# Chunked attention values computed channel by token in column groups, and a 20th place for expert weights in the constants' memory

## The edit

Branch B's softmax weights are divided by their sum on VectorE before they are turned. In every second slot both heads of a pair are then multiplied with their values: the values (128 keys x 64 channels) are the stationary operand, the turned weights (256 or 128 tokens) move, and the heads write partitions 0 to 63 and 64 to 127 of one bank, with their matmuls alternating. The result is channel x token, so its transposes and the copy to the buffer before them are gone for B. The turned weights of the even head get a second buffer.

The two small weights of the input gates and of the router lie behind the constants; this memory, without the identity and three columns, is the new ring place, loaded after the router's selection. The ring has 20 places. The constants' first load shrinks from 643 to 131 columns, the rest comes with the second load.

```diff
 
 CONST = {}
 _at = 0
-for _name, _width in (("ident", 128), ("ones", 128), ("tri", 128), ("strict", 128), ("blocks", 128), ("eps", 1), ("slot", 1), ("slot_general", 1),
+for _name, _width in (("ident", 128), ("eps", 1), ("slot", 1), ("slot_general", 1), ("ones", 128), ("tri", 128), ("strict", 128), ("blocks", 128),
                       ("mask_chunk", 256), ("mask_tri", 256), ("iota", PAIRS), ("t5hot", 384)):
     CONST[_name] = (_at, _at + _width)
     _at += _width
 CONST_WIDTH = _at
 KEPT = CONST["t5hot"][0]
+PASSING = CONST["ones"][0]
 
 
 def constants():
...
         mid = sb("mid", [P, 2 * KD * SEQ + 3 * 4 * SEQ + 1024])
-        cst = sb("cst", [P, KEPT])
+        cst = sb("cst", [P, PASSING + CHUNK_FLOATS])
...
         bc_small = sb("bc_small", [P, 8 + 4 + EXPERTS])
-        w_if = sb("w_if", [P, KD, 8])
-        w_rt = sb("w_rt", [P, KD, GROUPS + EXPERTS])
+        w_if = cst[:, KEPT:KEPT + KD * 8].rearrange("p (k n) -> p k n", k=KD)
+        w_rt = cst[:, KEPT + KD * 8:KEPT + KD * (8 + GROUPS + EXPERTS)].rearrange("p (k n) -> p k n", k=KD)
...
         S2 = [work[:, 2816 + 384 * n:3200 + 384 * n] for n in range(2)]
-        PT = [work[:, 3584:3968]]
+        PT = [work[:, 3584:3968], work[:, 2816:3200]]
         hx = [work[:, 3968 + 256 * n:4224 + 256 * n].rearrange("p (t c) -> p t c", t=TT) for n in range(2)]
...
                 + places(stream, 8448, 1) + places(mid, CHUNK_FLOATS, 2) + places(gates, 0, 3) + places(stream, 0, 2)
-                + places(early, 3 * CHUNK_FLOATS, 2) + places(mid, 3 * CHUNK_FLOATS, 1) + places(mid, 0, 1))
+                + places(early, 3 * CHUNK_FLOATS, 2) + places(mid, 3 * CHUNK_FLOATS, 1) + places(cst, PASSING, 1) + places(mid, 0, 1))
...
 
+        def turned_weights(u):
+
+            return PT[1 if UNITS[u][0] == "B" and u % 2 == 0 else 0]
+
         def freed(i):
...
 
         def load_rest(sp):
 
-            rest_from = CONST["mask_chunk"][0]
+            rest_from = PASSING
             sp.dma_start(t5hot, consts[:, KEPT:]).then_inc(lead_in, 16)
             sp.dma_start(t5[:, :], t5_bias).then_inc(lead_in, 16)
...
-            sp.dma_start(cst[:, rest_from:], consts[:, rest_from:KEPT]).then_inc(lead_in, 16)
+            sp.dma_start(cst[:, rest_from:KEPT], consts[:, rest_from:KEPT]).then_inc(lead_in, 16)
...
-                        sp.wait_ge(hx_ready, NU)
+                        sp.wait_ge(hx_ready, len(normed))
...
                     load_chunk(sp, j)
                 sp.wait_ge(lg_done, 2)
                 load_chunk(sp, 17)
+                sp.wait_ge(sel_ready, 2)
+                load_chunk(sp, 18)
 
                 sp.wait_ge(ga_done, TT * KD // 2)
-                load_chunk(sp, 18)
+                load_chunk(sp, 19)
 
...
                 act.dma_start(small[NORM1:NORM1 + 8, :], norm1_g.rearrange("l (c p) -> (l c) p", p=P)).then_inc(norm1_in, 16)
-                first_part = CONST["mask_chunk"][0]
-                act.dma_start(cst[:, 0:first_part], consts[:, 0:first_part]).then_inc(const_in, 16)
+                act.dma_start(cst[:, 0:PASSING], consts[:, 0:PASSING]).then_inc(const_in, 16)
...
                         if u >= 1:
-                            act.wait_ge(pv_done, u)
-                        act.copy(PT[0], turn_ps[:, 0:384]).then_inc(pt_ready, 1)
+                            act.wait_ge(pv_done, u - u % 2 if UNITS[u][0] == "B" else u)
+                        act.copy(turned_weights(u), turn_ps[:, 0:384]).then_inc(pt_ready, 1)
 
...
                     u = unit_in_slot(i, 3)
                     if u is not None and u in turned:
                         br, h = UNITS[u]
-                        ch = h // 2 if br == "B" else h
-                        act.wait_ge(xt_done, turned.index(u) + 1)
-                        act.copy(branchT[:, BR[br], ch, :], outT_ps[:, 0:SEQ]).then_inc(branch_ready, 1)
+                        if br == "B":
+                            act.wait_ge(pv_done, u + 1)
+                            act.copy(branchT[:, BR[br], h // 2, :], value_ps[:, 0:SEQ]).then_inc(branch_ready, 1)
+                        else:
+                            act.wait_ge(xt_done, turned.index(u) + 1)
+                            act.copy(branchT[:, BR[br], h, :], outT_ps[:, 0:SEQ]).then_inc(branch_ready, 1)
...
 
                     u = unit_in_slot(i, 2)
-                    if u is not None:
+                    if u is not None and u in normed:
                         br, h = UNITS[u]
                         q, z = u % 2, u % 3
                         dve.wait_ge(pv_done, u + 1)
-                        nx = turned.index(u) if u in turned else turned.index(u + 1)
-                        if nx >= 2:
-                            dve.wait_ge(xt_done, nx - 1)
-                        H = hx[nx % 2]
-                        if br == "B":
-                            for t in range(TT):
-                                ins = dve.tensor_scalar(H[:, t, 64 * (h % 2):64 * (h % 2) + 64], value_ps[:, 64 * t:64 * t + 64],
-                                                        rc[z][:, t:t + 1], None, ALU.mult)
-                                if t:
-                                    ins.then_inc(hx_ready, 1)
-                                else:
-                                    ins.then_inc(v_step, 1)
-                                    steps += 1
-                                    dve.wait_ge(v_step, steps)
...
+                            steps += 1
+                            dve.wait_ge(v_step, steps)
+                        for t in range(TT):
+                            sc_ap = (rr if br == "A" else rsu)[z][:, t:t + 1]
+                            g_ap = out_gate[:, t, P * h:P * h + P] if br == "A" else gc08
+                            ins = dve.scalar_tensor_tensor(out=H[:, t, :], in0=value_ps[:, P * t:P * t + P], scalar=sc_ap, in1=g_ap,
+                                                           op0=ALU.mult, op1=ALU.mult)
...
                             if br == "B":
-                                dve.reciprocal(rc[z][:, 0:2], sm[z][:, 0:2]).then_inc(p_ready, 1)
+                                dve.reciprocal(rc[z][:, 0:2], sm[z][:, 0:2]).then_inc(v_step, 1)
+                                steps += 1
+                                dve.wait_ge(v_step, steps)
+                                dve.tensor_scalar(S1[q][:, 0:128], S1[q][:, 0:128], rc[z][:, 0:1], None, ALU.mult).then_inc(v_step, 1)
+                                steps += 1
+                                dve.tensor_scalar(S1[q][:, 128:384], S1[q][:, 128:384], rc[z][:, 1:2], None,
+                                                  ALU.mult).then_inc(p_ready, 1)
                             else:
...
-                    if u is not None:
+                    if u is not None and UNITS[u][0] != "B":
                         br, h = UNITS[u]
                         pe.wait_ge(pt_ready, u + 1)
                         if u >= 1:
                             pe.wait_ge(hx_ready, u)
-                        name, dv = dict(A=("av", 128), B=("bv", 64), C=("cv", 128))[br]
+                        name, dv = dict(A=("av", 128), C=("cv", 128))[br]
                         if h == 0:
                             wait_values(pe, name)
                         v = vals[:, VAL[name], :, dv * h:dv * h + dv]
                         pe.matmul(value_ps[:, 0:dv], PT[0][:, 0:128], v[:, 0, :], start=True, stop=True)
                         pe.matmul(value_ps[:, dv:2 * dv], PT[0][:, 128:256], v[:, 0, :], start=True, stop=False)
                         pe.matmul(value_ps[:, dv:2 * dv], PT[0][:, 256:384], v[:, 1, :], start=False, stop=True).then_inc(pv_done, 1)
+                    elif u is not None and u % 2:
+
+                        h = UNITS[u][1] - 1
+                        pe.wait_ge(pt_ready, u + 1)
+                        if h == 0:
+                            pe.wait_ge(hx_ready, len(normed))
+                            wait_values(pe, "bv")
+                        else:
+                            pe.wait_ge(branch_ready, turned.index(u))
+                        for keys_of, at in ((0, 0), (1, 128)):
+                            for j in range(2):
+                                v = vals[:, VAL["bv"], keys_of, B_DH * (h + j):B_DH * (h + j) + B_DH]
+                                ins = pe.matmul(value_ps[B_DH * j:B_DH * j + B_DH, at:SEQ], v, turned_weights(u - 1 + j)[:, 2 * at:2 * at + SEQ - at],
+                                                start=(keys_of == 0), stop=(keys_of == 1))
+                                if keys_of:
+                                    ins.then_inc(pv_done, 1)
                     u = unit_in_slot(i, 3)
-                    if u is not None and u in turned:
-                        nx = turned.index(u)
+                    if u is not None and u in normed:
                         pe.wait_ge(hx_ready, u + 1)
-                        if nx >= 1:
-                            pe.wait_ge(branch_ready, nx)
```

(19 more changed lines are left out.)

## What the kernel has to compute

```python
def one_chunk(c):
    ...
    s = jnp.einsum('blhd,bkhd->bhlk', qc, kc).astype(jnp.float32) * scale + bias
    s = jnp.where((start + kpos) >= 0, s, NEG)
    p = jax.nn.softmax(s, axis=-1).astype(v.dtype)
    return jnp.einsum('bhlk,bkhd->blhd', p, vc)
...
y = g[..., 0, :] * (ha @ w_br[0]) + g[..., 1, :] * (hb @ w_br[1]) + g[..., 2, :] * (hc @ w_br[2])
...
for e in range(N_EXPERTS):
    he = jax.nn.silu(t @ w_gate[e]) * (t @ w_up[e])
    out = out + combine[:, e:e + 1] * (he @ w_down[e])
```

## The kernel as it stood

| what | before |
|---|---|
| time, median of 3 (range) | 584.14 us (583.91 to 584.3) |
| profiled execution: time / span | 583.2 / 581.1 us |
| TensorE (PE) busy | 562.3 us, 97% |
| VectorE (DVE) / ScalarE (ACT) busy | 138.2 / 122.7 us |
| granted TensorE clock, all 40 slices | 0.9 or more of full speed |
| DMA moved | 150.71 MB, mean 259 GB/s |
| DMA, slices 21 to 26 of 40 | 356, 411, 414, 120, 218, 216 GB/s |
| DMA, slices 27 to 38 of 40 | 418 to 422 GB/s |

### One profiled run, no edit

The page is one execution under the profiler, slowest core; times in us unless marked ns, Lnnn a source line. Parts: engine busy times, 40 slices in busy tenths (PEclk is TensorE's granted clock), DMA queues, the critical chain, the costliest instruction groups (busy, mean ns, idle before and its releaser), DMA issues.

```text
span 581.1 us, 8566 instructions
## 1 busy us (share of the span) xinstructions
PE 562.3 (97%) x3414; PEld 375.6 (65%) x3414; DVE 138.2 (24%) x514; ACT 122.7 (21%) x313; POOL 38.4 (7%) x40
## 2 busy tenths in 40 slices
PE   4999999999999999999999999999999999999886
PEld 3875488678856888888888467644555554444441
DVE  2440202234431221000121145233111112221112
ACT  4101212335643221510100024211111111111111
POOL 0011700100010000000023000000000000000000
PEclk9999999999999999999999999999999999999999
DMA  8939444441244223443499925599999999999992
GB/s 273 309 137 379 145 144 145 145 145 42 104 145 145 99 73 119 145 144 145 144 356 411 414 120 218 216 422 420 422 418 421 421 420 421 421 420 421 420 383 79
DMA packets 41462, 150.71 MB, mean 259 GB/s; under 512 B 6300, under 2 KB 8780, under 8 KB 29004
## 3 DMA queue, kind: packets, MB, share of 16 engines
q1 hardware_dynamic: 40640, 149.25, 65.6%
q10 hardware_dynamic: 780, 0.89, 0.4%
HBM read 149.07 MB, written 1.05 MB: 258 GB/s over the span
## 4 chain that ended last, share of the span: by engine, by line
PE 80%; DMA 10%; SPq 6%; DVE 1%; ACT 1%; issue 0%; DVEq 0%; ACTq 0%
PE piece L1573 29%; PE piece L1554 10%; DMA early<-in_w_e_up_dram 9%; PE piece L1596 7%; SPq L433 5%; PE sum_ps L527 5%; PE piece L1653 5%; PE score L527 4%; PE score L580 2%; PE outT_ps L580 2%; PE piece L598 2%; PE score L1464 2%; SPq L431 2%; PE sum_ps L481 1%; PE sum_ps L1523 1%; PE turn_ps L1481 1%
## 5 line engine op out<-in xcount | busy, mean ns | idle before, releaser
L1573 PE MATMUL piece<-mid,stream 128*128 128x256 f32 x768 | 170.5, 380 | 0.5 <-DVE st L1025 0.3
L1573 PEld LDWEIGHTS piece<-mid,stream 128*128 128x128 f32 x768 | 144.4, 190 | 22.3 <-issue 3.3
L1554 PE MATMUL piece<-stream,mid 128*128 128x512 f32 x128 | 57.1, 595 | 0.0
L1596 PE MATMUL piece<-mid,stream 128*128 128x256 f32 x192 | 41.6, 379 | 0.0
L1554 PEld LDWEIGHTS piece<-stream,mid 128*128 128x128 f32 x128 | 23.7, 190 | 26.4 <-issue 26.3
L1596 PEld LDWEIGHTS piece<-mid,stream 128*128 128x128 f32 x192 | 36.5, 190 | 5.0
L598 PE MATMUL piece<-work 64*128 64x512 f32 x52 | 25.8, 615 | 0.3 <-ACT work L589 0.3
L527 PE MATMUL sum_ps<-early,work 128*64 128x256 f32 x128 | 25.2, 381 | 0.0
L589 ACT COPY work<-score 128x512 f32<-128x512 f32 x16 | 9.4, 586 | 61.9 <-PE score L580 54.5
L527 PE MATMUL score<-early,work 128*64 128x256 f32 x176 | 21.7, 380 | 0.3 <-DMA stream<-in_w_e_gate_dram 0.3
L527 PE MATMUL sum_ps<-mid,work 128*64 128x256 f32 x96 | 21.5, 381 | 0.0
(11 more groups left out here) (302 smaller groups left out, 775.5 us busy)
## 6 DMA issues: line engine op xcount, KB each, us to landing
stream<-in_w_in_dram SPq DMA_DIRECT2D x15, 2048.0 KB, 7.7
early<-in_w_e_up_dram SPq DMA_DIRECT2D x14, 1024.0 KB, 25.0
early<-in_w_e_gate_dram SPq DMA_DIRECT2D x9, 1024.0 KB, 19.2
expert<-in_w_e_gate_dram SPq DMA_DIRECT2D x8, 1024.0 KB, 24.3
mid<-in_w_e_gate_dram SPq DMA_DIRECT2D x7, 1024.0 KB, 14.5
gates<-in_w_e_up_dram SPq DMA_DIRECT2D x7, 1024.0 KB, 16.0
stream<-in_w_e_down_dram SPq DMA_DIRECT2D x7, 1024.0 KB, 17.9
early<-in_w_e_down_dram SPq DMA_DIRECT2D x7, 1024.0 KB, 27.6
```

The lines of the kernel that those rows point to most:

```text
L1554: ins = pe.matmul(ps[:, :], hT[:, k, P * n:P * n + P], w[:, k, :], start=(k == 0), stop=(k == KD - 1))
L1573: ins = pe.matmul(ps[:, SEQ * half:SEQ * half + SEQ], w[:, k, P * ch:P * ch + P], hT[:, k, :], start=(k == 0), stop=(k == KD - 1))
L1596: ins = pe.matmul(piece_ps[i % 2][:, SEQ * half:SEQ * half + SEQ], w[:, k, P * ch:P * ch + P], branchT[:, BRANCH_ORDER[j // 4], k, :], sta ...
```

## Expected

TensorE was taken to bound the mixers and the weights' DMA transfer the expert stage. Gains of 3.1 (heads), 2.5 (ring) and 0.6 us (start) sum to 6.2 us, giving 577.9 us, between 575.8 and 580.6.

## Timing with the edit

Run time went down by 0.76%.

| what | before | changed |
|---|---|---|
| time, median (range) | 584.22 us (583.91 to 584.35) | 579.48 us (579.08 to 580.5) |
| ratio | | 0.9924, interval 0.9912 to 0.9937 |
| profiled execution: time / span | 583.2 / 581.1 us | 579.45 / 577.7 us |
| TensorE busy | 562.3 us | 560.5 us |
| granted TensorE clock | 1.0 | 0.999 |

A forecast was written before the change was run, and what follows sets the result against it.

The forecast's parts named there:

- the ring: Expert stage's weight transfer: chunk 18 loads into idle transfer time, leaving one MB less for the saturated stretch; 2.5 us.
- the heads: TensorE in the mixers' B heads: 0.68 us of matmuls replace 1.46 us a pair; 3.1 us over four pairs.
- the start: First norm, waiting for the constants until 6.93 us: a fifth of the columns should land earlier, about 0.6 us.
- Idle transfer time: Transfer at 0 GB/s from 362 to 366 us: 1.05 MB moved there saves 2.5 us at 0.421 MB/us.
- The forecast's start: Load of chunk 18: can start once the selection is done, about when the second gather starts at 361.31 us.
- Column groups overlap: B's value matmuls with 64 stationary columns, alternating between halves: 0.11 us a 256-column record, where full-width ones need 0.22 us.
- The multiplications on VectorE: Extra multiplications, some 0.5 us a B head, lie ahead of the next slot's transposes and fit in the 7.07 us piece.
- the forecast's way to end slower: B's eight slots: late multiplications, TensorE waits about 1 us each, no overlap (1.3 us a pair); near 587 us; slower: 0.03.

## Review

### Why the prediction was nearly right in time, and where its sum was not

The forecast was 577.9 us, faster by 6.2 us; the kernel took 579.48 us, faster by 4.7 us. The direction and the range held. Of the three terms one held (the ring, 2.5 us forecast and 2.4 us measured), one was half again too large (the heads, 3.1 us for 2.0 us) and one wasn't there (the start, 0.6 us). Both errors go the same way, so the small miss isn't one error hiding another.

**The cause of the gain.** It is two separate gains of about 2 us that add. The ring: with the new place taken away and all else changed, the kernel took 582.29 us, and the stretch from the end of the mixers to the last chunk's landing was 206.26 us in place of 203.80 us. The heads: with B's heads put back and the ring kept, it took 581.99 us, and the stretch of the mixers was 318.41 us in place of 316.39 us. By the traces that is 2.4 + 2.0 = 4.4 us of the 4.7 us; the remaining 0.3 us is less than the 1.4 us over which the changed kernel's own executions spread. The whole times give 2.8 and 2.5 us for the two, together 5.3 us, more than the gain itself; they hold the scatter of the start, which the two stretches leave out.

**Idle transfer time (held).** The prediction said that one more megabyte could be moved while the transfer stands still between 362 and 366 us, worth 1.05 MB at 421 GB/s, 2.5 us. Measured were 2.4 us: the load is issued at 360.00 us, and the stretch went from 0 to 266 GB/s. With the same 20 places but that chunk loaded only at 370.65 us, the kernel took 581.81 us, and the gain of the place was gone. So it isn't the depth of the ring. The forecast's start, about when the second gather starts, was right too: the load goes out at 360.00 us and that gather's matmuls start at 360.12 us. Once the transfer runs at 421 GB/s, its end is fixed by the bytes that are left.

**The heads (right mechanism, term too large).** A pair is two heads of branch B. The prediction took 1.46 us of value products and transposes a pair away and put 0.68 us of records in, a gain of 3.1 us over four pairs. The removed part was right: 0.61 + 0.62 + 0.22 = 1.45 us. So were the prices of the records: within the block, two records of 256 columns, one of each head, take 199.15 - 198.94 = 0.21 us, and two of 128 columns take 199.26 - 199.15 = 0.11 us. At these rates the eight records need about 0.65 us. The step that failed is what the sum put at nothing, the borders of the block, where the stationary operand changes from 128 columns to 64 and back. Inside the block the first two records take 0.27 us and the last two 0.21 us, so it lasts 0.80 us. Ahead of it, from the start of the turn transposes to the start of the products, it is now 0.42 us, where it was 0.33 us: the last transpose is followed after 0.20 us, where it was 0.11 us. Behind it the piece takes 7.10 us to the next group, where it took 7.06 us. The borders cost 0.15 + 0.09 + 0.04 = 0.28 us a pair, and the sum becomes 1.45 - 0.65 - 0.28 = 0.52 us a pair and 2.1 us in all, against 2.03 us measured.

The borders follow the stationary width and not the second column group: with both heads in one group, the block again took about 0.15 us more than its records. The trace shows TensorE's weight loads idle for 0.17 us before the block and again behind it:

```profile
198.67 0.63 PEld L1511 LDWEIGHTS value_ps<-work,early 128*64 128x64 f32 x8 [0.17 <-issue]
...
199.47 0.19 PEld L1591 LDWEIGHTS piece<-mid,stream 128*128 128x128 f32 x1 [0.17 <-issue]
```

In the kernel before, where the width stays at 128 columns, no such gap stands before or behind the products. The Trainium skill, page "TensorEngine Tiling (Array Packing)", section "Key Properties", says that a change of the tiling mode drains the engine; the two gaps, at the only places of this slot where the stationary width changes, agree with it, but no run isolated a drain.

**Column groups overlap (held).** The prediction took the rate of a 64-column matmul from the expert passes, 0.11 us for 256 columns in place of 0.22 us. Putting both heads in one column group raised the block from 0.80 to 1.45 us and the kernel to 582.41 us, while the order of the four matmuls didn't matter (0.81 us and 580.21 us head by head). The Trainium skill, page "TensorEngine Tiling (Array Packing)", section "Theoretical Speedup", gives up to 2x for a dimension of at most 64; these runs show 2x between the borders (0.21 us for two records of 256 columns, 0.22 us for one where both heads share a group) and 1.45 / 0.80 = 1.8 for the whole block. Without the second group nothing would be won: the old kernel's products and transposes of a pair took 1.45 us too.

**The start (failed).** The prediction said that the first norm would begin about 0.6 us earlier because the load it waits for shrinks to a fifth of its columns. There was room for it. In the kernel before, ScalarE stood still for 1.18 us until this load had landed:

```profile
7.01 0.29 ACT L804 ACTIVATE st<-st,cst 128x1 f32<-128x1 f32 x1 [1.18 <-DMA cst<-constants_dram]
```

The 0.6 us itself is read from no row. The load lands no sooner: the short one took 5.39 to 6.12 us in six traces, the long one 5.49 and 5.51 us in two. With the long load put back into the changed kernel the time was 579.85 us, within the scatter of the changed kernel's 579.48 us. The step that failed is that fewer bytes land earlier, for a load of 128 rows that shares the DMA engines with megabytes of other loads; while it was under way they were busy for 0.94 of the time in the kernel before. The load's queue moved fewer bytes after the change, but as many packets (packets, MB, share of 16 engines; before, then changed):

```profile
q10 hardware_dynamic: 780, 0.89, 0.4%
...
q10 hardware_dynamic: 780, 0.62, 0.4%
```

The Trainium skill, page "DMA: Bandwidth & Descriptors", section "Queues, rings and completion order", says that each DMA engine takes turns between its queues packet by packet; a landing that hardly depends on the row length is in line with that, but no run shows which packets went between these rows.

**The multiplications on VectorE (held).** The prediction said that dividing the weights before the transposes costs about 0.5 us a head that nobody waits for. They end at 201.81 us, and the transposes that need them start at 207.43 us. So the forecast's way to end slower, near 587 us, found none of its conditions: no wait on VectorE, and a block of 0.80 us in place of 1.3 us. Its price was low by its own terms: eight waits of 1 us, less 0.6 us in the heads, 2.5 us in the ring and 0.6 us at the start, lead from 584.1 us to 588.4 us.

### What to carry to other kernels

In a stage that ends when a saturated transfer ends, look for an idle stretch before the saturation and for memory that is already dead in it. What counts is when the extra load starts, not how many buffers there are: the same buffer filled about 10 us later shortened the stage by 0.1 us only. From 368 to 372 us the changed kernel still moves only about 90 GB/s, which no run tried to use. A product whose result has 64 rows should be paired with another in the other column group (0.80 us against 1.45 us for a pair), and the change of the stationary width be counted, 0.28 us a pair here. A sum of steady rates, right for every record, still misses what a change between two kinds of records costs, so look at both borders of a block too.

### What the runs showed of the hardware that was not expected

The order of the matmuls of two column groups made no difference to their overlap: alternating, or two and two, the eight records took 0.80 and 0.81 us. A narrow moving operand saved next to nothing in the kernel before. Its value products move 64 columns; the first two records of a head take 198.52 - 198.35 = 0.17 us, but the next two 198.74 - 198.52 = 0.22 us, and so do the last:

```profile
198.52 0.39 PE L1494 MATMUL value_ps<-early,work 128*128 128x64 f32 x2
198.74 0.39 PE L1495 MATMUL value_ps<-early,work 128*128 128x64 f32 x2
```

The transposes, which move 128 columns, take 208.10 - 207.88 = 0.22 us for two as well.

The time to the first pieces varies by more than many a change is worth: in eight traces the T5 matmuls near 33 us started between 33.08 and 34.58 us. Two things make it up. The constants landed between 6.80 and 7.54 us, and the first 16 records of the projection took 3.69 to 4.80 us; the rest up to these matmuls is 22.58 or 22.59 us in all eight:

```profile
11.92 3.69 PE L1573 MATMUL piece<-mid,stream 128*128 128x256 f32 x16 [0.25 <-DVE mid L1002]
...
12.19 4.80 PE L1591 MATMUL piece<-mid,stream 128*128 128x256 f32 x16
```

The first row is of the kernel before, the second of the run with the new place filled late. Why these records are slower in some executions is not shown; the granted clock reads 1.00 in both stretches. So a difference of one profiled pair at the start (here +0.85 us) says little about the kernels.
